# Attention's weight blocks in two parts, v projections moved, two rotation buffers, and MLP squares on ScalarE

## What was changed

Attention's four blocks are now loaded in two parts on two semaphores: columns 0 to 6143 (q, k, v) and 6144 to 8191 (output rows). Part one of block p + 2 is issued behind the last rotation of head 2p + 1, part two behind that of head 2p + 3 or the last output product of pair p, whichever is later in the step order; before, a whole block was issued two steps behind that output product. Of the 16 v groups of a head pair, eight move to the first eight steps of the odd head. Transposes move behind the values of their step. `qn` and `qp` get two buffers each, with a semaphore each; `c_sq` shares memory with `c_n[1]`, with a wait for it. In both MLPs, the squares of the third and fourth tile of the norm move from GpSimd to ScalarE, spread over the first four matmul groups of the first two tiles; TensorE's sums of them come one group later. The block w1 of the second MLP (`a0 + 4`) keeps its line.

```diff
@@ -114,6 +114,7 @@
 SPLIT = [BIDX[b] for b in (("ada", 0, 0), ("ada", 0, 1), ("ada", 0, 2), ("glaA", 0), ("glaB", 0), ("glaA", 1), ("glaB", 1))]
+SPLIT += [BIDX[("att", p)] for p in range(4)]
 H_COUNT = {i: sum(SLOT[j] == SLOT[i] for j in SPLIT if j <= i) for i in SPLIT}
@@ -177,17 +178,16 @@
         h, r = s // 36, s % 36
         if pair_at(s) is not None:
-            fill[s + LAG_TR][0].append(("tr", pair_at(s)))
+            fill[s + LAG_TR][1].append(("tr", pair_at(s)))
         if h == 7:
...
         if h % 2 == 0 and r % 4 < 2 and r < 32:
             fill[s][1].append(("pa", h + 1, r // 4, r % 4))
+        if h % 2 and r < 8:
+            fill[s][0].append(("v", h // 2 + 1, r))
         if h % 2 and 7 <= r < 31:
             c, t = (r - 7) // 3, (r - 7) % 3
-            if t < 2:
-                fill[s][1].append(("pa", h + 1, c, t))
-            if t != 1:
-                fill[s][t // 2].append(("v", h // 2 + 1, 2 * c + t // 2))
+            fill[s][t // 2].append(("v", h // 2 + 1, 8 + c) if t == 2 else ("pa", h + 1, c, t))
     need = {0: (0, 1), 1: (2, 3), 2: (2, 3), 3: (0, 1)}
@@ -225,6 +225,10 @@
 O_LAST = {p: max(s for s, parts in enumerate(FILL) for part in parts for item in part if item[:2] == ("o", p))
           for p in range(4)}
+
+
+PA_LAST = {h: max(s for s, parts in enumerate(FILL) for part in parts for item in part if item[:2] == ("pa", h))
+           for h in range(1, 8)}
@@ -403,7 +407,7 @@
-    return ("psq" if n in LEAD or n == 0 and (k % 2 or tb > 1) else "sq", n, tb, k)
+    return ("psq" if n in LEAD and lead_place(n, tb) < 2 or n == 0 and (k % 2 or tb > 1) else "sq", n, tb, k)
@@ -478,8 +482,8 @@
                                     B.hT[:, k, ts_(tb)], start=(k == 0), stop=(k == 7))
                 ins.then_inc(*T.done("w1", l, g, tb, j))
-                if g == 0 and p < 2 and j < 4:
-                    for k in range(2 * j, 2 * j + 2):
+                if g == 0 and p < 2 and 1 <= j < 5:
+                    for k in range(2 * j - 2, 2 * j):
                         pe_norm_step(pe, T, B, free, 1 + 2 * l, LEAD[1 + 2 * l][p + 2], k)
@@ -823,7 +827,10 @@
     else:
         p, j, dch = item[1:]
-        wt = B.wsl[SLOT[BIDX[("att", p)]]]
+        blk = BIDX[("att", p)]
+        wt = B.wsl[SLOT[blk]]
+        if j == 0 and dch == 0:
+            pe.wait_ge(B.hsem[SLOT[blk]], B.hval(blk))
         b = O_BANK[(p, j, dch)]
@@ -953,7 +960,10 @@
                 b = ((g * 8 + p) * 8 + j) % 4
                 act.activation(B.msq[j % 2], B.PS[b], AF.Square).then_inc(*T.done("msq", l, g, tb, j))
-                if g == 0 and p < 2 and j == 5:
+                if g == 0 and p < 2 and j < 4:
+                    for k in range(2 * j, 2 * j + 2):
+                        act_square(act, T, B, 1 + 2 * l, blocks[p + 2], k)
+                if g == 0 and p < 2 and j == 6:
                     act_rstd(act, T, B, 1 + 2 * l, blocks[p + 2])
@@ -1126,9 +1136,10 @@
         act.activation(B.qn0[GROUPS_0.index(g) % 2], B.PS[pa_bank(h, g)], AF.Copy).then_inc(*T.done("aqn", h, g))
         return
-    if (h, g) != (1, 0):
-        act.wait_ge(B.rotsem, 64 * (8 * h - 8 + g))
-    act.activation(B.qn, B.PS[pa_bank(h, g)], AF.Copy).then_inc(*T.done("aqn", h, g))
+    at = 8 * h - 8 + g
+    if at >= 2:
+        act.wait_ge(B.rotsem[at % 2], 64 * (at // 2))
+    act.activation(B.qn[at % 2], B.PS[pa_bank(h, g)], AF.Copy).then_inc(*T.done("aqn", h, g))
@@ -1519,7 +1530,8 @@
     gate = B.modv[:, 48 + 16:48 + 24]
     dve.wait_ge(*T.need("w2", 0, 3, 3, 7))
-    dve.memset(B.qp, 0.0).then_inc(*T.done("qpz"))
+    dve.memset(B.qp[0], 0.0)
+    dve.memset(B.qp[1], 0.0).then_inc(*T.done("qpz"))
     for p in range(2):
@@ -1541,6 +1553,8 @@
             for qh in range(2):
                 dve.wait_ge(*T.need("arc", n, qh))
+                if n % 2 and n > 1:
+                    dve.wait_ge(*T.need("ass", n // 2 - 1))
                 dve.tensor_tensor(B.c_n[n % 2][:, qh], out_bank(B, qh)[:, :, 0:128],
@@ -1614,6 +1628,16 @@
     i = BIDX[name]
+    if name[0] == "att":
+        if name[1] < 2:
+            pool.wait_ge(*T.need(*w_free(W_BEFORE[i])))
+        elif half:
+            pool.wait_ge(*T.need("ao", name[1] - 2, 2, 7))
+        else:
+            pool.wait_ge(*T.need("apa", 2 * name[1] - 3, 7))
+        part = slice(6144, 8192) if half else slice(0, 6144)
+        pool.dma_start(out=B.wsl[SLOT[i]][:, part], in_=B.wblk_d[i][:, part]).then_inc((B.wsem, B.hsem)[half][SLOT[i]], 16)
+        return
     if half == 0 and W_BEFORE[i] is not None:
@@ -1651,8 +1675,9 @@
 def pool_rotate_sum(pool, T, B, h, g):
-    pool.wait_ge(B.rotsem, 64 * (8 * h - 8 + g + 1))
-    pool.tensor_tensor(B.t2, B.qp, B.S_[:, ts_(g % 4)], ALU.mult).then_inc(*T.done("at2", h, g))
+    at = 8 * h - 8 + g
+    pool.wait_ge(B.rotsem[at % 2], 64 * (at // 2 + 1))
+    pool.tensor_tensor(B.t2, B.qp[at % 2], B.S_[:, ts_(g % 4)], ALU.mult).then_inc(*T.done("at2", h, g))
     pool.wait_ge(*T.need("at2", h, g))
@@ -1700,20 +1725,20 @@
     pool_weights(pool, T, B, 5, m0 + 2)
     pool_squares(pool, T, B, 1, LEAD[1][0:2])
-    pool_weights(pool, T, B, m0 + 2, m0 + 3)
-    pool_squares(pool, T, B, 1, LEAD[1][2:4])
-    pool_weights(pool, T, B, m0 + 3, a0 + 2)
+    pool_weights(pool, T, B, m0 + 2, a0 + 2)
     for g in GROUPS_0:
         pool_rotate_sum_0(pool, T, B, g)
     for s in range(2, NALL):
-        for p in range(2):
-            if s == O_LAST[p] + 2:
-                pool_weights(pool, T, B, a0 + 2 + p, a0 + 3 + p)
         if s == O_LAST[2] + 2:
...
             if item[0] == "pa" and item[3] == 1:
                 pool_rotate_sum(pool, T, B, item[1], item[2])
+        for p in range(2):
+            if s == PA_LAST[2 * p + 1] + 4:
+                pool_half(pool, T, B, ("att", p + 2), 0)
+            if s == max(PA_LAST[2 * p + 3] + 4, O_LAST[p] + 2):
+                pool_half(pool, T, B, ("att", p + 2), 1)
         n = pair_at(s - LAG_SQ)
@@ -1725,9 +1750,7 @@
     pool.wait_ge(*T.need("aoT", 31))
     pool_weights(pool, T, B, a0 + 5, a0 + 6)
-    pool_squares(pool, T, B, 3, LEAD[3][2:4])
-    pool_weights(pool, T, B, a0 + 6, a0 + 7)
-    pool_weights(pool, T, B, a0 + 7, NBLK)
+    pool_weights(pool, T, B, a0 + 6, NBLK)
@@ -1736,12 +1759,13 @@
     sp.wait_ge(*T.need("aqn", h, g))
-    if (h, g) != (1, 0):
-        sp.wait_ge(*(T.need("at2", h, g - 1) if g else T.need("at2", h - 1, 7)))
+    at = 8 * h - 8 + g
+    if at >= 2:
+        sp.wait_ge(*T.need("at2", (at - 2) // 8 + 1, (at - 2) % 8))
     else:
         sp.wait_ge(*T.need("qpz"))
     for r in (0, 8, 64, 72):
-        sp.dma_start(out=B.qp[r:r + 8, :], in_=B.qn[r ^ 8:(r ^ 8) + 8, :]).then_inc(B.rotsem, 16)
+        sp.dma_start(out=B.qp[at % 2][r:r + 8, :], in_=B.qn[at % 2][r ^ 8:(r ^ 8) + 8, :]).then_inc(B.rotsem[at % 2], 16)
@@ -1829,7 +1853,7 @@
         B.gainsem = es.enter_context(nc.semaphore("d_gain"))
         B.rwsem = es.enter_context(nc.semaphore("d_rw"))
-        B.rotsem = es.enter_context(nc.semaphore("d_rot"))
+        B.rotsem = [es.enter_context(nc.semaphore("d_rot%d" % i)) for i in range(2)]
         B.possem = es.enter_context(nc.semaphore("d_pos"))
@@ -1901,20 +1925,20 @@
         B.t1 = Uf(27648, 512)
         B.t2 = Uf(28672, 512)
-        B.qn = Ub(29696, 512)
+        B.qn = [Ub(29696, 512), Ub(18560, 512)]
         assert 30208 <= UEND
...
         half0 = [Uf(o + i * 1024, 512) for i in range(2)]; o += 2048
         B.c_d = [Uf(o + i * 1024, 512).rearrange("p (j c) -> p j c", j=4) for i in range(2)]; o += 2048
-        B.c_sq = Uf(o, 512).rearrange("p (j c) -> p j c", j=4); o += 1024
+        B.c_sq = half0[1].rearrange("p (j c) -> p j c", j=4)
         B.c_dn = Ub(o, 512); o += 512
-        B.qp = Ub(o, 512); o += 512
+        B.qp = [Ub(o + i * 512, 512) for i in range(2)]; o += 1024
         B.pT = [Ub(at, 1024).rearrange("p (i c) -> p i c", i=2) for at in (16512, 17536, o, o + 1024)]; o += 2048
...
         B.c_r = [small[:, 4 * i:4 * i + 4].rearrange("p (q i) -> p q i", q=2) for i in range(2)]
         B.c_ss, B.c_rs = small[:, 8:12], small[:, 12:16]
-        B.qn0 = B.qn, B.c_dn
+        B.qn0 = B.qn[0], B.c_dn
         B.t10 = B.t1, half0[0]
```

## The computation

```python
D_MODEL = 1024; SEQ = 2048; D_FF = 4096; DIFF_HEADS = 8; DIFF_DH = 64; ROPE_DIM = 16

def rmsnorm(x, g):
    return x * rsqrt(mean(x * x, -1) + NORM_EPS) * g

def rope_partial(x, cos, sin):          # first 16 of 64 columns of each half head
    x1, x2, rest = x[..., :8], x[..., 8:16], x[..., 16:]
    return concatenate([x1 * cos - x2 * sin, x2 * cos + x1 * sin, rest], -1)

# attention, for each of 8 heads (two softmaxes in one head, causal)
q, k, v = split(h @ w_in, 3)
q, k = rope_partial(q) * dh ** -0.5, rope_partial(k)
a = softmax(q1 k1^T) - lam * softmax(q2 k2^T)
o = rmsnorm(a @ v, subln_g) * (1 - lambda_init)
x = x + gate_t * (o @ w_o)
# MLP
h = rmsnorm(x, norm_g) * (1 + scale_c) + shift_c
x = x + gate_c * (square(relu(h @ w1)) @ w2)
```

## Where the time went without the edit

| | |
|---|---|
| median of 3 timed runs | 2040.13 us (2037.97 to 2312.86) |
| time of the profiled execution | 2039.75 us |
| its span, slowest core | 2038.7 us (cores: 2024.5 to 2038.7) |
| TensorE busy | 1821.0 us (89%) |
| VectorE, ScalarE, GpSimd busy | 49%, 40%, 15% |
| chain that ended last | TensorE 77%, VectorE 7%, issue 6%, ScalarE 3%, DMA 3%, GpSimd 2% |

### Profiler output for the unedited kernel

How to read it: one execution, slowest core, us unless ns; L and a number is a source line. 1 busy time by engine, 2 the same in 40 slices (tenths; PEclk the granted TensorE clock), 3 DMA queues, 4 the chain that set the end, 5 groups by cost and what they waited for, 6 DMA issues and landing times.

```text
span 2038.7 us, 35105 instructions; the slowest of 8 cores (2024.5 to 2038.7 us)
## 1 busy us (share of the span) xinstructions
PE 1821.0 (89%) x11190; PEld 916.2 (45%) x11380; DVE 1006.5 (49%) x1782; ACT 817.6 (40%) x1300; POOL 296.6 (15%) x287
## 2 busy tenths in 40 slices
PE   6999999789999999988898698698576999999997
PEld 2444554334444444435454354364342444444443
DVE  3355544674344443464446346446456643444447
ACT  2665555361120302464555455455462602021133
POOL 1210000510000000003332233233206000000000
PEclk9999999899999999999899799899897999999999
DMA  9624232605432442400000200200202222222004
GB/s 178 145 63 66 44 58 42 108 18 94 71 59 52 78 83 42 83 1 4 5 7 5 44 6 5 45 6 6 45 2 42 42 42 42 42 42 42 1 1 165
DMA packets 17390, 98.12 MB, mean 48 GB/s; under 512 B 3217, under 2 KB 6418, under 8 KB 11202
## 3 DMA queue, kind: packets, MB, share of 16 engines
q0 software_dynamic: 7088, 75.50, 21.0%
q1 hardware_dynamic: 10130, 20.38, 3.1%
HBM read 161.14 MB, written 8.39 MB: 83 GB/s over the span
## 4 chain that ended last, share of the span: by engine, by line
PE 77%; DVE 7%; issue 6%; ACT 3%; DMA 3%; POOL 2%; SPq 1%; DVEq 0%; ACTq 0%; POOLq 0%
PE ps L496 22%; PE ps L478 20%; PE ps L805 5%; PE ps L745 4%; PE ps L657 3%; PE ps L610 3%; PE ps L587 3%; PE ps L765 3%; PE ps L781 3%; PE ps L831 2%; DMA U<-U 2%; DVE xTs L1515 2%; PE ps L447 2%; PE ps L339 2%; DVE U L1254 1%
## 5 line engine op out<-in xcount | busy, mean ns | idle before, releaser
L478 PE MATMUL ps<-hTs,wsl 128*128 128x512 bf16 x1756 | 391.8, 380 | 12.4 <-DVE U L1275 7.2
L955 ACT ACTIVATE U<-ps 128x512 f32<-128x512 f32 x256 | 152.7, 596 | 479.5 <-PE ps L478 477.4
L496 PE MATMUL ps<-U 128*128 128x512 bf16 x1503 | 341.3, 379 | 2.3 <-issue 0.8
L1287 DVE SCALAR_TENSOR_TENSOR xTs<-ps,modv,xTs 128x512 f32<-128x512 f32 x256 | 192.1, 751 | 235.5 <-PE ps L496 235.5
L1275 DVE SCALAR_TENSOR_TENSOR U<-ps,U 128x512 bf16<-128x512 f32 x256 | 176.9, 691 | 244.4 <-ACT U L955 243.8
L1144 ACT ACTIVATE U<-ps 128x1024 bf16<-128x1024 f32 x224 | 227.1, 1023 | 157.7 <-PE ps L781 156.2
L478 PEld LDWEIGHTS ps<-hTs,wsl 128*128 128x128 bf16 x1792 | 175.7, 98 | 225.0 <-issue 17.1
L496 PEld LDWEIGHTS ps<-U 128*128 128x128 bf16 x1536 | 149.3, 98 | 180.9 <-issue 2.6
L805 PE MATMUL ps<-U 128*128 128x129 bf16 x2176 | 183.6, 226 | 11.9 <-DVE U L1544 11.0
L805 PEld LDWEIGHTS ps<-U 128*128 128x128 bf16 x2176 | 142.7, 100 | 61.8 <-issue 42.4
L781 PE MATMUL ps<-U 64*128 64x256 bf16 (+1 forms) x1152 | 114.1, 278 | 52.9 <-POOL U L1661 45.4
(11 more groups left out here) (149 smaller groups left out, 1962.3 us busy)
## 6 DMA issues: line engine op xcount, KB each, us to landing
wsl<-wblk POOLq DMA_DIRECT2D x22, 2048.0 KB, 15.7
U<-wblk POOLq DMA_DIRECT2D x7, 2048.0 KB, 16.0
wsl<-wblk POOLq DMA_DIRECT2D x11, 1024.0 KB, 13.9
outT<-xTs SPq DMA_DIRECT2D x32, 256.0 KB, 2.7
xTs<-xT SPq DMA_DIRECT2D x3, 2048.0 KB, 9.5
U<-U SPq DMA_DIRECT2D x224, 8.0 KB
xTs<-xT SPq DMA_DIRECT2D x2, 1024.0 KB, 9.0
U<-wblk POOLq DMA_DIRECT2D x2, 1024.0 KB, 13.6
```

The costliest lines, as they stand in the source:

```text
L478: ins = pe.matmul(B.PS[b], w1[:, k * 1024 + j * 128:k * 1024 + (j + 1) * 128], B.hT[:, k, ts_(tb)], start=(k == 0), stop=(k == 7))
L496: ins = pe.matmul(B.PS[b], w2[:, j * 1024 + dch * 128:j * 1024 + (dch + 1) * 128], B.hid[:, j, ts_(tb)], start=(j == 0), stop=(j == 7))
L955: act.activation(B.msq[j % 2], B.PS[b], AF.Square).then_inc(*T.done("msq", l, g, tb, j))
L1287: dve.scalar_tensor_tensor(B.xT[:, tb, dch, :], B.PS[b], gate[:, dch:dch + 1], B.xT[:, tb, dch, :], ALU.mult, ALU.add).then_inc(*T.done("x ...
```

## Forecast, written ahead of the run

TensorE was taken to set the time in attention. From 2040 us, stalls removed gave -26, moved v -13 and squares +1, summed to 2002 us; predicted were 2001 us, range 1987 to 2016.

## Timing with the edit

Change in run time: -0.37%.

The changed kernel takes 2031.35 us (median of 6 runs; lowest 2029.42), the kernel before 2039.3 us beside it. The ratio is 0.9963, with a 95% interval of 0.9948 to 0.9979: faster by 0.4%, some 8 us, where 38 us were forecast. (In some executions of either kernel one die ran at a lower clock; the ratios leave them out and the medians don't, so that differences of medians are good to about 1 us.)

What follows compares the result with a forecast made beforehand.

Steps and rivals of the forecast that it cites:

- That leaves 4.5 us for each of heads 1, 3 and 5, some 13 us.: Attention's odd heads: moving eight v groups saves 8 us in the middle, while the first eight steps grow from 12.4 to 15.6.
- The third load: w1 of the second MLP, issued just ahead of the last rotation before head 7; its place and stall were forecast to stay.
- slower rival: Late loads and denser odd-head starts make new waits, added squares hold up the first MLP group: 2045 us; no own chance.

## Review

### Why the prediction was wrong

Forecast were 2001 us (1987 to 2016), 38 us faster; measured were 2031.35 us, 8 us faster (ratio 0.9963). The main cause: the new fill order of odd heads costs 25.0 us, which eats most of what two other parts gain. With the fill alone put back as it was, the changed kernel takes 2006.38 us. Of the 25.0 us, 19.2 are the place of the next head's projections and 5.8 the moved v.

- **The step that failed: "That leaves 4.5 us for each of heads 1, 3 and 5, some 13 us."** It took the new fill (the work that TensorE does between an odd head's scores and values) for a move of the v groups of the next head pair alone. The same line puts both halves of a projection group (q and k of the next head) ahead of the values of their step, where they had stood behind them. All projection groups share one PSUM bank, which VectorE empties with a product with the cosine, and TensorE now reaches the bank too early: 21.7 us in 21 waits, 7 in each odd head, where it had waited 1.0 us. Put back behind the values, the projections give 2012.14 us, and an odd head's steps 8 to 30, of 36, fall from 49.5 to 44 us. In that stretch of head 3 TensorE was idle 2.7 us before, 8.0 us after, and 2.8 us with the projections put back. This was to be read from the diff: `fill[s][t // 2]` gives part 0 for t = 1 as well as for t = 0.

- **The moved v was mis-sized as well.** The forecast let eight groups cost 3.2 us in an odd head's first eight steps (15.6 us for 12.4) and save 8 us in the steps behind them. Measured, with the projections behind the values, v moved against v in its old steps: 5.6 to 6.0 us more at the start for some 4.3 us less behind it. The 12.4 us were read from the chain of the slowest core; on the median core these steps take 9.6 to 11.0 us, and in head 1 of one core TensorE was busy 9.22 of 9.63 us in them. There was no room for free work there, and v only changed places. Nor did TensorE wait more or less once v had left: in steps 8 to 30 of head 3 TensorE is idle 2.8 us with all of v in them and 2.8 us with v moved. About five of the eight groups left that stretch, as it is cut here, and they took 3.6 us of busy time with them. Another order of v and projections did not bring the loss back (2012.58 us, TensorE busy 41.34 of 42.91 us); what the 5.8 us are made of stays open.

- **The loads: mechanism right, size nearly.** The load ahead of the last rotation made the stalls. Behind it, two of three vanish, and alone this part gives 21.2 us (2018.36 us), where 26 were forecast. The forecast took the longest stall, 14.5 us, for both, and left 1.5 us of ordinary wait in place of each; the two were 14.5 and 13.5 us, and 2.8 us of wait were left of each, which makes 22.4 us. The third load stayed where it was, as forecast, and its stall too (11.6 us).

- **The squares: forecast 1 us slower, measured 10.4 us faster** (2029.18 us with this part alone). The forecast only looked at what ScalarE gets and not at what GpSimd loses. In layer 0's MLP one product of VectorE, 0.75 us by the median, took 14.56 us while GpSimd formed 16 squares without a break (15.99 us), and TensorE waited 7.2 us for the bank; the page of the kernel before had it at its costliest line, the w1 matmul: 12.4 us idle, of which VectorE's product of the hidden layer ended 7.2. With a wait between the same squares on GpSimd the product took at most 1.52 us and the kernel 2031.88 us. The product reads two operands from SBUF. The Trainium skill, SBUF — State Buffer, section "Who interferes with whom", says that a VectorE instruction with two SBUF inputs contends with a GpSimd instruction that reads SBUF, and that the port pair that they share is an exclusive lock; the trace agrees in kind, for VectorE's product with one SBUF input just ahead (402.60 us) took its usual 0.69 us. In size the trace goes further: one square lasts about 1 us, and the product was shut out by all that were left of the 16. It is no rule that the runs bear out everywhere: beside 16 unbroken squares in layer 1 two such products took 1.10 and 1.52 us. Why layer 0's did not get in stays open. In the first weight group of layer 1's MLP the same part changed nothing (60.6 us before, 60.9 us after): there the longest such products took 1.5 us.

- **The rest** (transposes behind the values, second rotation buffer, shared square buffer) was taken for nothing: 2039.5 - 21.2 - 10.4 = 2007.9 us, and 2006.38 us were measured with all but the fill. The 1.5 us between are hardly more than the medians are good for. The rest was never run by itself, and it isn't nothing everywhere: with it, beside the kernel with the loads alone, the first eight steps of heads 3 and 5 take 0.7 and 1.5 us less, and those of heads 2 and 4, like their middles, 0.4 to 0.7 us more.

- **Small slips.** By the forecast's own numbers an odd head gains 4.7 us and not 4.5, and its sum is 2002 us and not 2001; nothing hangs on either. The 2045 us of its slower rival are given without a sum.

### What to carry to other kernels

Read where each item of a schedule lands, not only the item that the change speaks of: an index shared by two kinds of work moved the projections ahead of the pass that gave VectorE time to empty their one PSUM bank, and that cost 19.2 us, nearly all that the loads gained (21.2 us). Work moved into another stretch pays only if TensorE is idle there, which the busy time of that stretch shows before one builds it. Small transfers that release a critical sum are best issued ahead of a large load. And look for the single instruction that takes many times its median: here one VectorE product with two SBUF operands, beside a run of GpSimd squares, was worth 7.6 to 10.4 us, and waits between the squares or their move to ScalarE cured it.

### What the runs showed of the hardware

- During an unbroken run of 16 GpSimd squares (15.99 us) one VectorE instruction with two SBUF operands was held for 14.56 us, on each of the eight cores alike; with waits between the squares the longest took 1.52 us. Elsewhere in the same execution two such instructions, begun inside another unbroken run of 16 squares, took 1.10 and 1.52 us.
- GpSimd stood idle for 12.90 to 15.68 us until four transfers of 8 KB each, issued behind a 2 MB load, were there; without a load ahead of them, 4.64 us (use at 1151.62).
- Loads of 1.5 and 2 MB at the starts of heads 1 and 3 did not slow TensorE: 9.3 and 9.7 us for eight steps with them (the kernel of 2006.38 us), 9.6 and 10.7 us before without.
